# Attention with side projections two matmuls at a time and scores ahead of values; last stage with other first steps

## The diff under test

In attention a z block is issued in four parts of two matmuls (iterations 0 to 3 and 7 to 10); queries move to iteration 5, key and value steps to 12 and 14, turned rows to 13. Scores go three iterations ahead. Each iteration first waits for its exponential, then issues the scores of iteration n+3, and then the values of n; in the first iteration of an item a z part stands between the two. In the last stage the gate and GLU biases are loaded and halved in the setup, the post norm has a semaphore of its own, some first loads are issued by ScalarE's queue, the weights of one branch are no longer halved by GpSimd (a factor of 0.5 goes into the product `z * yg`), and the first chunk's memory attention begins after four `silu` tiles, with the others between its heads and the GLU behind it.

```diff
@@ setup_sp, setup_dve
+    sp.dma_start(out=T["gb"][:], in_=col_view(H["glu_b"]), ...).then_inc(S["ld_cc"], 16)
+    sp.dma_start(out=T["bg"][:], in_=H["b_gate"].rearrange("o (k p) -> p (o k)", p=128), ...).then_inc(S["ld_cc"], 16)
...
+    dve.wait_ge(S["ld_cc"], 32)
+    c.on(dve.tensor_scalar(out=T["gbh"][:], in0=T["gb"][:], scalar1=0.5, ...))
+    c.on(dve.tensor_scalar(out=T["bgh"][:], in0=T["bg"][:], scalar1=0.5, ...))
+    c.on(dve.memset(T["mhalf"][:], -0.5))
@@ attention
-LA = 2
+LA = 3
-Q_AT, TR_AT, KV_AT, Z_AT = 3, 11, (6, 13), (0, 8)
+Q_AT, TR_AT, KV_AT, Z_AT = 5, 13, (12, 14), (0, 7)
@@ m_pe
-    def z_half(qi, i, half):
+    def z_part(qi, i, part):
...
-        for k in range(4 * half, 4 * half + 4):
+        for k in range(2 * part, 2 * part + 2):
...
     def values(n):
-        pe.wait_ge(S["m_p"], n + 1)
...
     for n in range(NITEM * NPAIR):
         qi, p = divmod(n, NPAIR)
+        pe.wait_ge(S["m_p"], n + 1)
         if n + LA < NITEM * NPAIR:
             scores(n + LA)
+        if p == 0:
+            z_part(qi, 0, 0)
         values(n)
         for i in range(2):
-            if p in (Z_AT[i], Z_AT[i] + 1):
-                z_half(qi, i, p - Z_AT[i])
+            if p > 0 and p - Z_AT[i] in range(4):
+                z_part(qi, i, p - Z_AT[i])
@@ m_dve
             q_out(qi + 1)
+        z_out(qi, 1)
         if ("kv", h + 1, 2 * qg) in turn:
             kv_out(h + 1, 2 * qg)
-        z_out(qi, 1)
@@ c_sp
-    sp.dma_start(out=T["wgl"][:], ...).then_inc(S["ld_gl"], 16)
     load_q(0)
     load_z(0, 1)
-    load_y(0)
+    (the first 4 of 8 groups of y, by SyncE)
     load_z(0, 2)
     load_z(0, 0)
-    load_hT(0)
     load_wg(0)
-    (loads of gb and bg)
     load_wg(1)
     load_wg(2)
...
-    sp.dma_start(out=T["gpost"][:], ...).then_inc(S["ld_cc"], 16)
+    sp.dma_start(out=T["gpost"][:], ...).then_inc(S["ld_gp"], 16)
@@ c_pool
-    pool.memset(T["mhalf"][:], -0.5).then_inc(S["c_setup"], 1)
-    pool.wait_ge(S["ld_wb"], 48)
-    pool.tensor_scalar(out=T["wbr"][:, 0], in0=T["wbr"][:, 0], scalar1=0.5, ...).then_inc(S["c_half"], 1)
@@ c_act
-    act.wait_ge(S["c_setup"], 3)
-    for i in range(12):
+    act.dma_start(out=T["chT"][0][:], in_=H["hsc"][0]).then_inc(S["ld_hT0"], 16)
+    act.dma_start(out=T["wgl"][:], ...).then_inc(S["ld_gl"], 16)
+    (the other 4 of 8 groups of y, by ScalarE's queue)
+    for i in range(4):
         tanh_z(0, i)
-    for m in range(4):
-        tanh_gl(0, m)
     for c in range(NQ):
         for h in range(4):
             exp(c, h)
             if c > 0:
                 square(4 * c - 4 + h)
+            else:
+                tanh_z(0, 4 + 2 * h)
+                tanh_z(0, 5 + 2 * h)
+        if c == 0:
+            for m in range(4):
+                tanh_gl(0, m)
@@ c_dve (the same order for silu and gated_y)
-        dve.tensor_tensor(out=z, in0=z, in1=T["yg"][n % 2][:], op=ALU.mult).then_inc(S["c_zm0"], 1)
+        dve.scalar_tensor_tensor(out=z, in0=z, scalar=0.5, in1=T["yg"][n % 2][:], op0=ALU.mult, op1=ALU.mult).then_inc(S["c_zm0"], 1)
...
-    dve.wait_ge(S["ld_cc"], 48)
-    dve.wait_ge(S["c_setup"], 1)
-    (gbh and bgh, halved here)
@@ c_pe
-    for m in range(4):
-        glu(0, m)
...
         gate(c, 0)
         turn_rows(c, 3)
+        if c == 0:
+            for m in range(4):
+                glu(0, m)
+            pe.wait_ge(S["ld_wb"], 48)
```

More of the change, by code:

```diff
@@ L122, in setup_sp @@
     sp.dma_start(out=T["patf"][:], in_=H["cpat"]).then_inc(S["ld_pat"], 16)
+    sp.dma_start(out=T["gb"][:], in_=col_view(H["glu_b"]), allow_slow_non_contiguous=True).then_inc(S["ld_cc"], 16)
+    sp.dma_start(out=T["bg"][:], in_=H["b_gate"].rearrange("o (k p) -> p (o k)", p=128), allow_slow_non_contiguous=True).then_inc(S["ld_cc"], 16)
 def setup_pool(pool, H, T, S):
@@ L323, in setup_dve @@
     c.on(dve.tensor_copy(out=T["pat"][:], in_=T["patf"][:]))
+    dve.wait_ge(S["ld_cc"], 32)
+    c.on(dve.tensor_scalar(out=T["gbh"][:], in0=T["gb"][:], scalar1=0.5, scalar2=None, op0=ALU.mult))
+    c.on(dve.tensor_scalar(out=T["bgh"][:], in0=T["bg"][:], scalar1=0.5, scalar2=None, op0=ALU.mult))
+    c.on(dve.memset(T["mhalf"][:], -0.5))
     return c
@@ L649, in m_uses @@
                 add("q", qi + 1)
+            if p == TR_AT and qi > 0 and (qi - 1) // NQ % 2 == 1:
+                add("t", qi - 1)
             if p in KV_AT and h + 1 < 8 and 2 * qg + KV_AT.index(p) < 12:
                 add("kv", h + 1, 2 * qg + KV_AT.index(p))
-            if p == TR_AT and qi > 0 and (qi - 1) // NQ % 2 == 1:
-                add("t", qi - 1)
     add("t", NITEM - 1)
@@ L786, in q_proj @@
         o.then_inc(S["m_side"], 1)
-    def z_half(qi, i, half):
+    def z_part(qi, i, part):
         c = qi // NQ
-        if half == 0:
+        if part == 0:
             pe.wait_ge(S["m_free"], turn["z", qi, i] - 1)
@@ L794, in z_half @@
             pe.wait_ge(S["ld_zh%d" % (c % 2)], 16 * (c // 2 + 1))
-        for k in range(4 * half, 4 * half + 4):
+        for k in range(2 * part, 2 * part + 2):
             o = pe.matmul(side[:, :], lhsT=T["wzz"][qi % 2][:, i, k, :], rhs=T["zh"][c % 2][:, k, :], start=(k == 0), stop=(k == 7))
-        if half == 1:
+        if part == 3:
             o.then_inc(S["m_side"], 1)
@@ L1111, in c_tiles @@
     T["wo"] = sb(es, "wo", [128, 8, D], BF16)
[L1112 to L1116, removed]
     T["wgl"] = sb(es, "wgl", [128, 4, 512], BF16)
@@ L1155, in load_y @@
                 sp.wait_ge(S["c_yg"], 4 * c - 4)
-            v = H["ysc"].rearrange("(m g) J p c -> g J p m c", g=8)
             for j2 in range(2):
@@ L1159, in load_y @@
                     sp.dma_start(out=T["yT"][c % 2][g * 16:(g + 1) * 16, :, j2 * 256:(j2 + 1) * 256], in_=v[g, 15 - 2 * c - j2]).then_inc(S["ld_y%d" % (c % 2)], 16)
+    v = H["ysc"].rearrange("(m g) J p c -> g J p m c", g=8)
     def load_z(c, b):
@@ L1171, in load_q @@
             sp.dma_start(out=T["qm"][c % 2][:], in_=H["zsc"][c][:, Q_BLK:Q_BLK + 4]).then_inc(S["ld_q%d" % (c % 2)], 16)
-    sp.dma_start(out=T["wgl"][:], in_=H["glsc"].rearrange("(k p) c -> p k c", p=128)).then_inc(S["ld_gl"], 16)
     load_q(0)
     load_z(0, 1)
-    load_y(0)
+    for j2 in range(2):
+        for g in range(4):
+            sp.dma_start(out=T["yT"][0][g * 16:(g + 1) * 16, :, j2 * 256:(j2 + 1) * 256], in_=v[g, 15 - j2]).then_inc(S["ld_y0"], 16)
     load_z(0, 2)
     load_z(0, 0)
-    load_hT(0)
     load_wg(0)
-    sp.dma_start(out=T["gb"][:], in_=col_view(H["glu_b"]), allow_slow_non_contiguous=True).then_inc(S["ld_cc"], 16)
-    sp.dma_start(out=T["bg"][:], in_=H["b_gate"].rearrange("o (k p) -> p (o k)", p=128), allow_slow_non_contiguous=True).then_inc(S["ld_cc"], 16)
     load_wg(1)
@@ L1186, in c_sp @@
         sp.dma_start(out=T["wbr"][:, b], in_=H["wbsc"][b].rearrange("(k p) c -> p k c", p=128)).then_inc(S["ld_wb"], 16)
-    sp.dma_start(out=T["gpost"][:], in_=H["post_norm"].partition_broadcast(128)).then_inc(S["ld_cc"], 16)
+    sp.dma_start(out=T["gpost"][:], in_=H["post_norm"].partition_broadcast(128)).then_inc(S["ld_gp"], 16)
     for c in range(NQ):
@@ L1202, in c_pool @@
     sso = T["sso"]
-    pool.memset(T["mhalf"][:], -0.5).then_inc(S["c_setup"], 1)
-    pool.wait_ge(S["ld_wb"], 48)
-    pool.tensor_scalar(out=T["wbr"][:, 0], in0=T["wbr"][:, 0], scalar1=0.5, scalar2=None, op0=ALU.mult).then_inc(S["c_half"], 1)
     def rstd(ti):
@@ L1215, in rstd @@
             pool.wait_ge(S["c_ot"], ti - 1)
-        if ti == 0:
-            pool.wait_ge(S["c_setup"], 1)
         pool.tensor_tensor(out=sso[:, 6 + i % 2:7 + i % 2], in0=sso[:, 4:5], in1=T["mhalf"][:], op=ALU.pow).then_inc(S["c_rs"], 1)
@@ L1239, in c_pool, with c_act @@
         pool.wait_ge(S["st_out%d" % i], 16 * len(range(i, NT, 3)))
-def c_act(act, T, S):
+def c_act(act, H, T, S):
     PS = T["PS"]
@@ L1276, in exp @@
         act.activation(out=T["pmT"][n % 2][:], in_=T["PSP"][3][:, :], func=AF.Exp, scale=MSCALE).then_inc(S["c_e"], 1)
-    act.wait_ge(S["c_setup"], 3)
-    for i in range(12):
+    act.dma_start(out=T["chT"][0][:], in_=H["hsc"][0]).then_inc(S["ld_hT0"], 16)
+    act.dma_start(out=T["wgl"][:], in_=H["glsc"].rearrange("(k p) c -> p k c", p=128)).then_inc(S["ld_gl"], 16)
+    v = H["ysc"].rearrange("(m g) J p c -> g J p m c", g=8)
+    for j2 in range(2):
+        for g in range(4, 8):
+            act.dma_start(out=T["yT"][0][g * 16:(g + 1) * 16, :, j2 * 256:(j2 + 1) * 256], in_=v[g, 15 - j2]).then_inc(S["ld_y0"], 16)
+    for i in range(4):
         tanh_z(0, i)
-    for m in range(4):
-        tanh_gl(0, m)
     for c in range(NQ):
@@ L1350, in out_scale @@
         dve.wait_ge(S["c_rs"], ti + 1)
+        if ti == 0:
+            dve.wait_ge(S["ld_gp"], 16)
         if ti >= 3:
@@ L1353, in out_scale @@
         dve.scalar_tensor_tensor(out=T["ot"][ti % 3][:], in0=T["PSP"][1 + i % 2][:, :], scalar=T["sso"][:, 6 + i % 2:7 + i % 2], in1=T["gpost"][:], op0=ALU.mult, op1=ALU.mult).then_inc(S["c_ot"], 1)
-    dve.wait_ge(S["ld_cc"], 48)
-    dve.wait_ge(S["c_setup"], 1)
```

(33 more changed lines are left out.)

## The program it belongs to

```python
def reference(x, mem, positions, ...):          # x (8, 4096, 1024)
    h = rms_norm(x, pre_norm)
    proj = h @ w_in                              # 1024 x 6048
    u_ssm, z_ssm, c_q, c_kv, k_rope, z_mla, q_mem, z_mem, gate_logits = split_columns(proj)
    y_ssm = gelu(s5(u_ssm)); y_ssm = y_ssm * sigmoid(y_ssm @ glu_w + glu_b)
    # attention, 8 heads: q, k 64 + 32 rotary columns, v 64 columns
    q = rms_norm(c_q) @ w_q_up;  kv = rms_norm(c_kv) @ w_kv_up
    y_mla = softmax(q k^T / sqrt(96)) v          # full, 4096 x 4096 per head
    y_mem = softmax(q_mem k_mem^T / sqrt(128)) v_mem
    gates = sigmoid(gate_logits + b_gate)        # three of 1024 columns
    merged = sum_b gates_b * ((silu(z_b) * y_b) @ w_branch_b)
    return x + rms_norm(merged @ w_out, post_norm)
```

## Baseline

| what | before |
|---|---|
| time, median of 3 runs | 2644.09 us |
| the profiled execution: time, span of its slowest core | 2651.4 us, 2649.9 us |
| TensorE matmul busy | 2070.2 us, 78% |
| ScalarE busy | 1427.6 us, 54% |
| idle of the values' matmuls (L830) ahead of them; of that behind `OB` of VectorE | 53.8 us; 37.2 us |
| granted clock in the 40 slices, attention and last stage | 0.9 of full speed, nearly all |
| first load of the last stage issued (L1173) | 1847.15 us |

### One profiled run, no edit

How to read it: one execution, slowest core, us unless ns; L and a number is a source line. 1 busy time by engine, 2 the same in 40 slices (tenths; PEclk the granted TensorE clock), 3 DMA queues, 4 the chain that set the end, 5 groups by cost and what they waited for, 6 DMA issues and landing times. The chain is left out here.

```text
span 2649.9 us, 49272 instructions; the slowest of 8 cores (2616.9 to 2649.9 us)
## 1 busy us (share of the span) xinstructions
PE 2070.2 (78%) x17408; PEld 1085.0 (41%) x17408; DVE 1143.2 (43%) x1730; ACT 1427.6 (54%) x1805; POOL 629.5 (24%) x412
## 2 busy tenths in 40 slices
PE   0233354559999999899999999797299999999997
PEld 0111122225555554455555544375044444444443
DVE  4635756453233333333333322285344445444532
ACT  1021111128888888788888888676233334333431
POOL 0035996000000000000000000285123333333322
PEclk9666666769999999999999999899599999999998
DMA  6096332234444446644344443342536645664543
GB/s 123 1 157 102 95 107 76 80 46 89 73 84 70 79 73 105 113 87 103 78 95 83 103 87 79 89 139 64 160 112 152 148 130 116 155 146 132 117 96 72
DMA packets 312172, 266.01 MB, mean 100 GB/s; under 512 B 207952, under 2 KB 239440, under 8 KB 307152
## 3 DMA queue, kind: packets, MB, share of 16 engines
q1 hardware_dynamic: 226144, 201.51, 28.7%
q0 software_dynamic: 64528, 59.15, 16.0%
q10 hardware_dynamic: 21264, 2.20, 0.6%
HBM read 229.17 MB, written 95.40 MB: 122 GB/s over the span
## 5 line engine op out<-in xcount | busy, mean ns | idle before, releaser
L873 ACT ACTIVATE PTp<-psa 128x1024 bf16<-128x1024 f32 x1024 | 970.6, 1039 | 151.4 <-PE psa L818 146.4
L818 PE MATMUL psa<-QT,KT 96*128 96x512 bf16 x2048 | 615.0, 381 | 3.2 <-DVE QT L907 3.2
L830 PEld LDWEIGHTS psa<-VA,PTp 128*128 128x128 bf16 x8192 | 362.2, 97 | 376.1 <-issue 242.3
L830 PE MATMUL psa<-VA,PTp 128*128 128x65 bf16 x8192 | 415.9, 193 | 53.8 <-DVE OB L929 37.2
L1463 PE MATMUL psa<-c_hT,wg 128*128 128x512 bf16 x1536 | 365.4, 381 | 5.5 <-DMA wg<-wsc 5.5
L1294 ACT ACTIVATE gth<-psa,bgh 128x512 f32<-128x512 f32 x192 | 132.0, 687 | 301.2 <-PE psa L1463 301.2
L918 DVE CAST zo<-psa 128x512 bf16<-128x512 f32 x128 | 88.5, 691 | 429.3 <-PE psa L796 429.3
L796 PE MATMUL psa<-zh,wzz 128*128 128x512 bf16 x1024 | 264.6, 381 | 4.9 <-issue 3.1
L1463 PEld LDWEIGHTS psa<-c_hT,wg 128*128 128x128 bf16 x1536 | 149.7, 98 | 186.2 <-issue 12.2
L586 PE MATMUL psa<-ident_b,hb 128*128 128x128 bf16 x256 | 29.6, 287 | 240.0 <-DVE hT L534 172.4
L1478 PE MATMUL psa<-zT,wbr 128*128 128x512 bf16 x768 | 196.7, 380 | 1.5 <-DVE ot L1353 1.5
(11 more groups left out here) (221 smaller groups left out, 2459.2 us busy)
## 6 DMA issues: line engine op xcount, KB each, us to landing
wg<-wsc SPq DMA_DIRECT2D x192, 256.0 KB, 2.7
wzz<-wsc SPq DMA_DIRECT2D x64, 512.0 KB, 5.7
xt<-x SPq DMA_DIRECT2D x32, 512.0 KB, 5.0
zsc<-zo SPq DMA_DIRECT2D x64, 256.0 KB, 2.8
out<-x POOLq DMA_DIRECT2D x32, 512.0 KB, 4.7
out<-ot POOLq DMA_DIRECT2D x32, 512.0 KB, 6.5
zT<-zsc SPq DMA_DIRECT2D x24, 512.0 KB, 7.3
wsc<-w_in POOLq DMA_DIRECT2D x40, 256.0 KB, 6.1
```

Of the source, the lines that this page charges most:

```text
L818: o = pe.matmul(PS[2 * (n % 3) + i][:, :], lhsT=T["KT"][h % 2][0:96, kt * 128:(kt + 1) * 128], rhs=T["QT"][qi % 2][0:96, :], start=True, s ...
L830: o = pe.matmul(PS[6][:, q * 65:(q + 1) * 65], lhsT=T["PTp"][n % 3][:, i * 512 + q * 128:i * 512 + (q + 1) * 128], rhs=T["VA"][h % 2][:, k ...
L873: act.activation(out=T["PTp"][n % 3][:], in_=T["PSP"][n % 3][:, :], func=AF.Exp, scale=scale).then_inc(S["m_p"], 1)
```

## Forecast, written ahead of the run

It took attention to be bound by ScalarE's exponentials with TensorE almost as loaded, and the last stage's start by the post norm. 2644 - 64 (attention) - 36 (last stage) = 2544 us, range 2485 to 2592 us.

## Measured

Faster: a run takes 1.4% less time than it did.

The changed kernel takes 2605.71 us (median of 4 runs) against 2641.63 us before; the ratio is 0.9861, 95% interval 0.9837 to 0.9885, so it is 1.4% faster. One of the four runs of either kernel was slow (2885.88 and 2707.99 us, the latter at a lower granted clock on one die); slow runs count in these two medians and in no other number here. The forecast was 2544 us with a range from 2485 to 2592 us. The profiled execution took 2600.9 us, its slowest core 2599.4 us.

The account below looks back on a forecast made before the run.

Parts of the forecast that it names:

- The last stage: Last stage: its start no longer hangs on the post norm and begins when the queries land, 36 us saved.
- The mechanism in attention: Attention: z parts of two matmuls cost 0.6 us of a longer lead per four, which removes most ScalarE gaps.
- the forecast's 64 us: Attention: each of 64 items falls from 17.5 to 16.5 us, saving 64 us.
- The step that failed: Attention item: TensorE's own 15.1 us, about 0.9 us waiting after the queries and some 0.5 us of other waits, 16.5 us.
- the first term: Attention: the matmul after the queries, with two iterations between instead of three, waits about 0.9 us instead of 0.21 us.
- The second term: Attention: TensorE's own sum per item is 15.1 us, with some 0.5 us for normed rows and row turns.
- The base: Attention before the change: exponentials busy 970.6 us and idle 151.4 us, 1122 us or 17.5 us per item.
- That TensorE has no slack: Attention: TensorE's 15.1 us per item is no less than the exponentials' 15.2 us, so any stall lengthens the item.
- The rival: Attention, set up for the experiments: values behind later scores and three probability tiles hold the exponentials, 98 us; no chance given.

## Looking back

### Why the forecast gained too much: one bank that waits for three operations

The kernel became 1.4% faster, 2641.63 to 2605.71 us, and the forecast of 2544 us with a range down to 2485 and up to 2592 us was too fast. The main cause of the small gain is one wait in attention: with it removed, attention was 87 us shorter. The query projection leaves its result in the only PSUM bank that the side products share, VectorE reads it there with three operations of 0.7 us, and the changed schedule puts the next z part only two iterations behind. TensorE stands 1.28 us for it in nearly every item, 81 us in 63 waits, and with it both the scores and the values that the exponentials need. With one edit on VectorE that copies the bank first and frees it at once, TensorE's program left as it was, that wait vanished, attention fell from 1110 to 1023 us and the kernel to 2518.65 us.

- **The last stage, forecast 36 us shorter because its start would no longer hang on the post norm's load: right.** The stretch from its first load to its first branch product went from 84.7 to 44.6 us (median of eight cores). The changed setup and last stage with the old attention took 2606.6 us, the whole of the measured gain.
- **The mechanism in attention, z blocks in parts of two and a longer lead: right.** The spacing of the exponentials behind a z block fell from 1.86 and 1.56 us to 1.19 and 0.92 us. With the bank freed early the new schedule is 92 us shorter than the old one, 1114.8 to 1023.2 us; the forecast's 64 us had a stall of 0.9 us per item, 58 us in all, counted in.
- **The step that failed is the size of two terms in TensorE's item.** The forecast added 15.1 us of TensorE's own work, 0.9 us of standing behind the queries' rotation and 0.5 us of other waits: 16.5 us. The item measured 17.35 us on core 0, as before. The stall is the first term: the wait is 1.28 us, and the item falls by 1.34 us, from 17.35 to 16.01 us, when the bank is freed early. The 0.9 us came from a wait of 0.21 us in the old schedule and one iteration of 0.67 us less. But TensorE now comes to the bank 0.86 us earlier, 1.94 us behind the start of the queries' matmuls instead of 2.80 us, and its next matmul begins 0.36 us behind VectorE's last read instead of 0.14 us.
- **The second term is TensorE's own work, put at 15.1 us with 0.5 us of waits.** With the bank freed early 16.01 us are left, and the trace of that kernel says what they are (starts on core 0, medians). An iteration without side work takes TensorE 0.68 us from scores to scores, one with a z part or the queries 1.11 us, and a key or value step adds 0.43 us; the first iteration of such an item takes 1.43 us. In the 42 items with key or value steps TensorE finds every exponential already done from the second iteration on, and in 31 of them in the first too. So such an item is TensorE's own work and what it waits at the start: 15.95 us, and 16.65 us where rows are turned as well. The forecast had 0.9 us for queries, keys and rows together; by these rows queries and two steps alone are 1.3 us.
- **What the two terms make.** They are 0.44 us (1.34 against 0.9) and 0.41 us (16.01 against 15.6) per item, together 54 us over 64 items, of the 60 us by which attention fell short of its forecast.
- **The base was somewhat wide as well.** 17.5 us per item came from busy and idle time of the one core shown; that core's exponentials ran 1122 us, where the median of the eight is 1114.8 us, 17.4 us per item. That is 7 us of the 60.
- **That TensorE has no slack, so that any stall lengthens the item, held.** That is why a wait of a little over a microsecond, at one place of an item, could take back all that was removed at four others.
- **The rival: that the exponentials are held by the values behind later scores and by three probability tiles.** The trace names the values as the releaser for 98 us. With a fourth tile that wait fell to 15 us, the one behind the scores rose in its place to some 80 us, and attention gained 3 us. The name was that of the last event, not the cause.
- **Moving the queries one iteration away** from the z part that waits gained 10.5 us only: the wait split into 39 us behind the rotation and 34 us ahead of the queries, for the emptying of the z block. The early release alone, put into the old schedule, made attention 17 us longer, since there a key step comes three iterations behind and VectorE was still busy with the queries' chain, now one operation longer. The schedule and VectorE's chain have to be looked at together.

The Trainium skill, Perfetto Trace Analysis, section Optimization Strategy, says that a gap that repeats on the engine that should be saturated can mean that there is not enough SBUF or PSUM for the next tile. The trace agrees: the same 1.24 us on ScalarE in item after item, behind a single shared bank. The Trainium skill, Perfetto Trace Analysis, section Optimizing Scalar/DVE Operations, says that breaking up instructions may let work complete sooner where ScalarE or VectorE is not saturated but causes bubbles on other engines. No run here breaks an instruction up. VectorE is busy for 44% of the span, and freeing the bank after one operation instead of three was worth 87 us.

What stays open: why the z matmuls begin 0.36 us behind VectorE's last read and the keys' 0.14 us; whether the 16.0 us of TensorE's work can be brought nearer to the 14.5 us of exponentials back to back (16 x 0.904 us), which was not tried; and how the last stage's 40 us divide between the loads, the order and the small VectorE operation told of at the end.

### What to carry to other kernels

A shared buffer is held until its last reader has finished, so count for each user the time from its product to the release, and compare it with the time in which the issuing engine comes to the next user. If the chain of readers is long, try to copy first and release, and check that the engine that copies is free again for the next user: here this gained 87 us in one schedule and lost 17 us in another. Moving the user by one iteration mostly moved the wait. Add up the issuing engine's own work from all of its iterations, the small ones too. Measure a pipeline's gain by the spacing of the starts: a releaser names the last event, which may itself be held up by something else, and idle time leaves out delays that hide under the end of the instruction ahead.

### What the runs showed of the hardware

A VectorE operation on four columns per partition took 8.23 us in the old last stage, while GpSimd halved a weight tile. Timeline of the kernel before on core 5:

```profile
1883.53 10.59 POOL L1205 TENSOR_SCALAR wbr<-wbr 128x4096 bf16<-128x4096 bf16 x1 [36.28 <-DMA wbr<-wbsc]
...
1885.91 8.23 DVE L1357 TENSOR_SCALAR gbh<-gb 128x4 f32<-128x4 f32 x1 [46.23 <-DMA gpost<-post_norm]
```

Both end within 0.02 us of each other (1883.53 + 10.59 and 1885.91 + 8.23), and so it is on all eight cores, where the small operation took 7.6 to 9.4 us. In the changed kernel the same operation stands in the setup with no GpSimd work beside it:

```profile
L327 DVE TENSOR_SCALAR gbh<-gb x1: 161/161/161, 139.5 to 139.5; 128x4 f32<-128x4 f32 x1
```

All of the last stage waited for it, so some 8 of the 40 us there may come from this alone; no run took it apart. The Trainium skill, SBUF — State Buffer, section Who interferes with whom, says that a `tensor_scalar` of VectorE can run in a mode that needs the port pair shared with GpSimd, and that whoever issues first then holds the pair for its whole instruction while the other blocks. The order and the ends in the trace agree (GpSimd began 2.38 us earlier); no view shows the mode itself.
